# Moving three weight splits and two selection rounds between batches of a state-space stage

## What was changed

Two of the selection rounds of batch 1 move from behind its state stretch to ahead of it. On GpSimd the split of `ga1` moves from batch 2 to batch 1, that of `gb0` from batch 3 to batch 2, and that of `glu` from behind the end of the last state stretch into batch 3, where the wait for that end goes; each stands behind `output_blocks` and ahead of the `gelu_low` of the batch before.

```diff
-CHOSEN = (((8, 0), (7, 0)), ((15, 0), (2, 0)), ((0, 4), (0, 2)), ((0, 4), (0, 2)))
+CHOSEN = (((8, 0), (7, 0)), ((17, 0), (0, 0)), ((0, 4), (0, 2)), ((0, 4), (0, 2)))
...
             split("za")
             turns(0)
             split("ga0")
-            for b, name in ((1, None), (2, "ga1"), (3, "gb0")):
+            for b, name in ((1, "ga1"), (2, "gb0"), (3, "glu")):
                 turns(b)
                 output_blocks(b)
-                if name:
-                    split(name)
+                split(name)
                 gelu_low(b - 1)
-            pool.wait_ge(s_hout, 4)
-            split("glu")
             gelu_low(3)
             split("zb")
```

## What the kernel has to compute

```python
proj = h @ w_in
xa, za, q, k, v, zb, qi, ki, wi, ga, gb = jnp.split(proj, IN_SPLITS, axis=-1)

ya = jax.nn.gelu(s5_mixer(xa, a_re, a_im, b_re, b_im, c_re, c_im, d_skip, log_dt))
g = ya @ w_glu + b_glu
ya = g[..., :SSM_WIDTH] * jax.nn.sigmoid(g[..., SSM_WIDTH:])
ya = (ya * jax.nn.silu(za)) @ w_a_o

yb = dsa_mixer(...)    # score = indexer, masked causally; _, sel = lax.top_k(score, 256); attention over sel
yb = (yb * jax.nn.silu(zb)) @ w_b_o
merged = jax.nn.sigmoid(ga) * ya + jax.nn.sigmoid(gb) * yb
return x + gate[:, None] * (merged @ w_out)
```

## Baseline

| | |
|---|---|
| median of 3 runs | 1995.46 us (1995.11 to 1996.03) |
| the profiled execution | 1995.11 us, span 1993.3 us |
| busy: PE, DVE, ACT, POOL | 1913.6, 1098.6, 780.6, 564.1 us |
| weight load, issue to landing (median) | 8.2 us |
| state stretches of VectorE, batches 1, 2, 3 | 326.10 to 345.47, 387.53 to 406.90, 447.37 to 466.76 us |
| POOL busy in those three stretches | 0.00, 0.00, 0.00 us |
| small instruction of a bit count (128x4, L2011) | 0.17 us; 0.97 us beside the split of glu |

### One profiled run, no edit

One profiled execution on the slowest core, in us unless ns is written; L12 is line 12 of the kernel. 1 busy time (PEld: TensorE's weight loads), 2 busy tenths in 40 slices (PEclk: granted clock), 3 DMA queues, 4 the chain that ended last, 5 costly groups with the idle time before them and its releaser, 6 DMA issues.

```text
span 1993.3 us, 27065 instructions
## 1 busy us (share of the span) xinstructions
PE 1913.6 (96%) x10730; PEld 943.8 (47%) x10730; DVE 1098.6 (55%) x2205; ACT 780.6 (39%) x1454; POOL 564.1 (28%) x498
## 2 busy tenths in 40 slices
PE   5999999999999998999999999999999999999898
PEld 5443355554444455444444555544455445544443
DVE  6418889999996667323445667510333323332527
ACT  5313454443214766213322668311333333334500
POOL 0021433551736112678312110211120222022240
PEclk8999999999999999999999999999999999999999
DMA  8110111221411102231311221011011001100302
GB/s 359 43 48 27 54 43 54 79 85 45 181 66 53 39 32 91 106 127 43 137 43 65 85 96 64 32 43 56 30 43 43 22 22 43 43 16 28 128 22 85
DMA packets 20958, 135.51 MB, mean 68 GB/s; under 512 B 2176, under 2 KB 2432, under 8 KB 15584
## 3 DMA queue, kind: packets, MB, share of 16 engines
q1 hardware_dynamic: 16608, 110.22, 14.9%
q0 software_dynamic: 4224, 23.56, 3.0%
HBM read 114.84 MB, written 18.94 MB: 67 GB/s over the span
## 4 chain that ended last, share of the span: by engine, by line
PE 79%; DVE 12%; ACT 4%; POOL 2%; issue 2%; DMA 1%; SPq 0%; DVEq 0%; POOLq 0%; ACTq 0%
PE ps L954 53%; PE ps L951 7%; DVE small L1986 3%; PE ps L1174 2%; DVE arena L1755 2%; PE ps L1045 2%; PE ps L1003 2%; PE ps L1068 2%; PE ps L1051 1%; PE ps L990 1%; POOL arena L641 1%; PE ps L1332 1%; PE ps L1018 1%; ACT arena L1508 1%; POOL W L650 1%
## 5 line engine op out<-in xcount | busy, mean ns | idle before, releaser
L954 PE MATMUL ps<-hT,W 128*128 128x512 bf16 x3456 | 806.8, 387 | 5.7 <-ACT arena L1430 2.3
L954 PEld LDWEIGHTS ps<-hT,W 128*128 128x128 bf16 x3456 | 326.2, 96 | 446.2 <-issue 31.0
L650 POOL TENSOR_TENSOR W<-W 128x512 bf16<-128x512 f32 x216 | 237.9, 1139 | 589.0 <-DMA W<-in_loads 558.7
L954 PE MATMUL ps<-W,arena 128*128 128x512 bf16 x1152 | 262.4, 388 | 2.3 <-DVE arena L2341 1.8
L1508 ACT ACTIVATE arena<-arena,small 128x128 f32<-128x128 f32 (+9 forms) x192 | 114.1, 641 | 203.3 <-DVE small L1846 173.5
L954 PEld LDWEIGHTS ps<-W,arena 128*128 128x128 bf16 x1152 | 110.8, 96 | 151.9 <-issue 2.3
L1501 ACT ACTIVATE arena<-arena,small 128x128 f32<-128x128 f32 (+9 forms) x192 | 122.9, 640 | 110.2 <-DVE small L1835 89.0
L951 PE MATMUL ps<-arena,W 128*128 128x512 f32 (+1 forms) x320 | 143.9, 604 | 1.5 <-DVE arena L1889 1.5
L954 PE MATMUL ps<-arena,W 128*128 128x512 bf16 x576 | 132.0, 390 | 4.1 <-POOL arena L710 3.0
L1835 DVE CUSTOM_DVE_ANT_0 arena<-ps,arena 128x256 f32<-128x256 f32 (+7 forms) x128 | 62.1, 517 | 122.3 <-PE ps L1051 107.7
L1986 DVE TENSOR_SCALAR_CACHE_REDUCE small<-arena,small 128x640 bf16<-128x640 f32 (+1 forms) x124 | 126.5, 1077 | 1.1
(11 more groups left out here) (325 smaller groups left out, 2560.1 us busy)
## 6 DMA issues: line engine op xcount, KB each, us to landing
W<-in_loads SPq DMA_DIRECT2D x34, 2048.0 KB, 8.2
gates_scratch<-arena SPq DMA_DIRECT2D x32, 256.0 KB, 2.0
arena<-gates_scratch POOLq DMA_DIRECT2D x2, 4096.0 KB, 12.6
arena<-sums_scratch SPq DMA_DIRECT2D x16, 512.0 KB, 3.7
arena<-in_x SPq DMA_DIRECT2D x2, 2048.0 KB, 10.6
W<-in_mods SPq DMA_DIRECT2D x2, 2048.0 KB, 19.2
hT<-in_mods SPq DMA_DIRECT2D x2, 2048.0 KB, 28.2
arena<-in_x POOLq DMA_DIRECT2D x1, 4096.0 KB, 13.5
```

What stands on the lines that cost most here:

```text
L650: last = nc.gpsimd.tensor_tensor(low(v), v, high(v), ALU.subtract)
L954: last = mm(o, left[:, :, a], right[:, :, b], start=(k == 0 and (a, b) == PRODUCTS[0]), stop=(k == steps - 1 and (a, b) == PRODUCTS[-1]))
```

## Expected

Between 284 and 493 us TensorE and VectorE were taken to pace each other. Rounds 1.2 plus ga1's split 3.2 less 1.3 given back made +3.1 us, so 1998.6 us, range 1994.0 to 2004.0.

## Measured

The kernel now needs 1.1% more time.

| | before | after |
|---|---|---|
| median, runs of the same chip | 1995.28 us (4 runs) | 2017.01 us (4 runs) |
| ratio after / before | | 1.0114, 95% interval [1.0098, 1.0131] |
| the profiled execution | 1995.11 us, span 1993.3 us | 2016.3 us, span 2014.5 us |
| state stretch of VectorE, batch 1 | 19.4 us | 27.1 us (329.30 to 356.42) |
| batch 2 | 19.4 us | 27.2 us (397.17 to 424.35) |

The kernel became 21.7 us slower by the medians, seven times the forecast +3.1 us. The recorded ratio stands a little above the quotient of the two medians, 1.0109; each median is of four runs, and 15 of the changed kernel are on record. All of the loss arises between 347 and 560 us: from 560.50 us on (539.28 before) TensorE is 21.2 us late, which is the difference of the two spans.

What follows compares the result with a forecast made beforehand.

Steps and rivals of the forecast that it cites:

- The two rounds cost TensorE 1.2 us in batch 1: Batch 1: two rounds of 1.51 us start the state stretch 3.0 us later; 1.8 us were spare, TensorE idles 1.2 us.
- The split of ga1 adds 3.2 us to batch 1: Batch 1 state stretch: ga1's split, from 339.1 us, slows six 1024-wide products by 3.2 us, all seen by TensorE.
- In batches 2 and 3 the splits fall partly on the scans, cost 1 to 2 us each, and TensorE's fillers hide it.: State stretches of batches 2 and 3: splits land earlier, partly on scans, for 1 to 2 us each, hidden by fillers.
- The counts give back about 2.3 us ahead of glu, of which 1.3 reach TensorE.: Stretch after batch 3: counts lose the splits' interference, about 2.3 us; 1.3 remain after TensorE's own later arrival.
- The prediction's slower case: All three batches: interference twice the estimate, time about 2004 us; slower as a whole was given chance 0.43.

## Afterwards

### Why the prediction was wrong: the interference was mis-sized, and TensorE felt it three times

The main cause: three weight splits on GpSimd, which read SBUF, now run inside the three state stretches of VectorE, whose scans and products mostly take both inputs from SBUF. There the two engines take turns, one instruction each. The stretches grew by 7.7, 7.8 and 4.2 us, and TensorE stood 9.19, 5.73 and 2.15 us for them. With the splits replaced by fills of the same outputs that read nothing, and all else of the change kept, the kernel took 1.0004 times the time of before, against 1.0114 with the splits. With the splits early and the two selection rounds put back it took 1.0077 times: with the rounds ahead the split of ga1 begins 9.8 us into the state stretch of batch 1 instead of 13.3 us, and catches three scans more.

Taking turns is seen instruction by instruction. From the timelines of DVE and POOL after, one scan and one part of the split of gb0, and below them one quiet scan of the kernel before:

```profile
409.21 1.46 DVE L2078 TENSOR_TENSOR_SCAN arena<-small,arena 128x256 f32<-128x256 f32 x1
```

```profile
408.70 1.42 POOL L650 TENSOR_TENSOR W<-W 128x512 bf16<-128x512 f32 x1
```

```profile
394.83 0.69 DVE L2081 TENSOR_TENSOR_SCAN arena<-small,arena 128x256 f32<-128x256 f32 x1
```

Scans and parts of the split follow each other at 1.38 us (scans start at 407.82, 409.21 and 410.59 us), while quiet scans follow at 0.6 us (4.77 us for eight) and quiet parts at 1.0 us (8.03 us for eight). So a scan is held up by 0.8 us, and a product of 1.2 us by about the same 0.8. The price goes by the number of instructions that meet, not by how long VectorE's are. It does go by GpSimd's: the low part of gelu, one instruction of 1.90 us when quiet, cost a product 1.6 us (2.80 against 1.22).

This agrees with the Trainium skill, page "SBUF — State Buffer", section "Who interferes with whom", by which a VectorE instruction with two SBUF inputs contends with a GpSimd instruction that reads SBUF, but not with one that only writes it, and a VectorE instruction with at most one SBUF input (outside the 2-port modes, which do contend) does not. The trace has all three cases: 1.46 us for a scan beside a split, 4.77 us for eight scans beside fills, and 2.35 us for two products that read PSUM beside a split.

Step by step:

- **The two rounds cost TensorE 1.2 us in batch 1.** About right: moved alone they left one wait of 1.63 us for VectorE, and the kernel took 1.0009 times the time of before [1.0000, 1.0018].
- **The split of ga1 adds 3.2 us to batch 1.** Wrong by more than half: 7.7 us. For a split alone the products were priced a little low (3.8 us for the first five of the six: 7.82 + 1.94 us against 4.76 + 1.23). Left out were the last three scans, 0.8 us each, and the low part of gelu right behind the split (2.75 us), beside which the last product took 2.80 us. The scans could be seen beforehand: the split was expected at 339.1 us, and the products, which began at 338.20 us, were to begin 3.0 us later, at 341.2 us.
- **In batches 2 and 3 the splits fall partly on the scans, cost 1 to 2 us each, and TensorE's fillers hide it.** This is the step that failed most. A scan also has two inputs in SBUF, and eight short ones can make eight meetings: 11.93 us for 4.77 of work in batch 2, and 7.93 in batch 3, where the split ended during the scans. The stretches grew by 7.8 and 4.2 us, past the fillers, and TensorE waited 5.73 and 2.15 us.
- **The counts give back about 2.3 us ahead of glu, of which 1.3 reach TensorE.** The 2.3 were right, the 1.3 too low: from the end of the last state stretch to the addition of the state outputs VectorE took 9.4 us (488.86 to 498.24) in place of 11.8 (466.76 to 478.51), and the wait ahead of glu fell by 2.6 us.
- **Nothing was set down for TensorE's clock.** After each wait the state products ran slow, as the windows of PE after and before show (stretch in us, its length, busy time and instructions of PE, PEld, DVE, ACT and POOL, granted clock, DMA share, GB/s):

```profile
356.47:363.36 6.89, 6.89 (x24) 5.72 (x25) 6.76 (x17) 0.00 (x0) 6.63 (x3) 0.76 0.00 0
...
356.47:359.00 2.53, 2.53 (x6) 2.08 (x7) 2.53 (x7) 0.00 (x0) 2.35 (x2) 0.50 0.00 0
```

```profile
347.10:352.28 5.18, 5.18 (x26) 4.45 (x24) 5.11 (x11) 1.88 (x2) 5.01 (x3) 1.00 0.14 52
```

The same products took 6.89 us at a granted clock of 0.76 in place of 5.18 at 1.00; for their first 2.5 us the clock was 0.50, the 1.2 GHz level. In the three batches this is 1.7 + 1.9 + 1.8 = 5.4 us.

The sum closes: 17.1 us of waits, 5.4 us of slow products, less 2.6 us ahead of glu and 0.6 us of a wait in batch 2 that is gone, make 19.3 of the 19.7 us by which glu starts later. After that the first glu group took 1.7 us less (21.78 us against 23.51, at a granted clock of 1.00 against 0.93), but the wait ahead of the second grew from 1.14 to 2.83 us, and that group took 23.33 us in place of 21.78, at 0.93: on balance another 1.5 us, 21.2 in all.

The prediction's slower case, about 2004 us with twice the interference in all three batches, named the right mechanism and was still 13 us short: the interference was more than twice the estimate, and the clock was left out.

### What to carry to other kernels

An idle engine beside a busy one is not free room: before moving GpSimd work under VectorE work, list for each instruction whether its inputs lie in SBUF or PSUM and count how many two-SBUF-input instructions meet how many reading GpSimd instructions; here each meeting with a split instruction cost about 0.8 us, whatever VectorE's instruction was worth alone. Work on GpSimd is better placed beside selection rounds and the large instructions of a count, which have one tensor input (before the change a 128x512 instruction of a round took 0.69 us and a 128x1024 one of a count 1.28 us, beside a split and without one), or beside instructions that read PSUM. It is not free there either: the three 128x4 instructions between two counts took 0.95 to 0.97 us beside the split of glu in place of 0.17, though one of them has a single tensor input. Where VectorE paces TensorE within 2 us, a loss of VectorE beyond that is paid by TensorE, and here it paid 1.7 to 1.9 us more each time in clock.

### What the runs showed of the hardware that was not expected

- A scan whose first input is one value per partition, repeated, still collides like a two-input instruction: 1.46 us beside a reading GpSimd instruction, 0.69 quiet.
- GpSimd fills of the same output, 0.68 us each, left VectorE's products and scans at their quiet times (4.76 us for four, 4.77 us for eight).
- After waits of 9.19, 5.73 and 2.15 us the granted clock of TensorE was at the lower level for the first state products; after a wait of 1.63 us, with the two rounds moved alone, it stayed at 1.00. The length of the wait alone did not decide it: ahead of the first glu units a wait of 3.67 us, again with the two rounds moved alone, left the clock at 1.00, and one of 2.16 us, with the split of glu alone moved early, was followed by 0.50. What else decided it stays open.
